# Joining the second pair's blocks in the last six places of the first scan instead of the last eight

### What is the reference?

```python
a_mat = jnp.where(strict, jnp.einsum('bhncd,bhnsd->bhncs', kb, k) * decay, 0.0) + jnp.eye(C)
sol = lax.linalg.triangular_solve(a_mat, rhs, left_side=True, lower=True, unit_diagonal=True)
u, w = sol[..., :Dv], sol[..., Dv:]
intra = jnp.einsum('bhncd,bhnsd->bhncs', q, k) * decay

def step(S, inp):                       # scanned over the chunks
    q_c, k_c, u_c, w_c, g_c, a_c = inp
    v_new = u_c - w_c @ S
    o = (q_c * jnp.exp(g_c)[..., None]) @ S + a_c @ v_new
    S = S * jnp.exp(g_last) + (k_c * jnp.exp(g_last - g_c)[..., None]).T @ v_new
    return S, o
```

### What does the change do?

```diff
     JOINS, todo_ = {}, [("T", a) for a in range(4)] + LEVELS
-    for i_, n_ in enumerate((2, 2, 3, 3, 3, 3, 2, 2)):
-        JOINS[i_ + 8], todo_ = todo_[:n_], todo_[n_:]
+    for i_, n_ in enumerate((2, 2, 4, 4, 4, 4)):
+        JOINS[i_ + 10], todo_ = todo_[:n_], todo_[n_:]
```

### Where does the old version spend its time?

How to read it: one execution, slowest core, us unless ns; L and a number is a source line. 1 busy time by engine, 2 the same in 40 slices (tenths; PEclk the granted TensorE clock), 3 DMA queues, 4 the chain that set the end, 5 groups by cost and what they waited for, 6 DMA issues and landing times.

```text
span 2779.2 us, 32975 instructions
## 1 busy us (share of the span) xinstructions
PE 2667.0 (96%) x13337; PEld 2144.6 (77%) x13337; DVE 1177.8 (42%) x1638; ACT 1057.4 (38%) x1556; POOL 1237.0 (45%) x714
## 2 busy tenths in 40 slices
PE   8999998988889999999999999899999999999997
PEld 6788875678868888878888777666788888788885
DVE  7575667665662222222222328677432222222223
ACT  5433346633544322223322324665442222332222
POOL 2222212653046554555555545311555455565554
PEclk9999998999989999999999999999999999999998
DMA  4224215441152223232222332000323223323331
GB/s 150 92 83 147 103 46 199 159 145 31 54 178 95 99 99 99 91 114 99 93 97 95 102 126 87 39 9 1 121 91 99 99 91 104 101 100 103 119 103 69
DMA packets 93304, 273.20 MB, mean 98 GB/s; under 512 B 25368, under 2 KB 25560, under 8 KB 93024
## 3 DMA queue, kind: packets, MB, share of 16 engines
q1 hardware_dynamic: 93152, 271.09, 28.7%
HBM read 240.05 MB, written 31.00 MB: 98 GB/s over the span
## 4 chain that ended last, share of the span: by engine, by line
PE 83%; DVE 7%; POOL 4%; ACT 3%; issue 1%; DMA 1%; SPq 0%; POOLq 0%; DVEq 0%; ACTq 0%
PE ps L363 24%; PE ps L364 23%; PE ps L365 23%; PE ps L921 2%; PE ps L885 2%; PE ps L901 2%; ACT t L379 2%; PE ps L519 1%; POOL t L1372 1%; POOL t L1369 1%; ACT t L984 1%; PE ps L1479 1%; DVE t L1035 1%; POOL t L440 1%; PE ps L1493 1%
## 5 line engine op out<-in xcount | busy, mean ns | idle before, releaser
L379 ACT ACTIVATE t<-t 128x1024 fp32r<-128x1024 f32 (+7 forms) x929 | 726.8, 825 | 1379.2 <-PE ps L365 637.1
L440 POOL TENSOR_TENSOR t<-t 128x1024 fp32r<-128x1024 f32 x356 | 861.7, 2425 | 859.4 <-ACT t L379 859.4
L363 PE MATMUL ps<-t 128*128 128x512 f32 (+1 forms) x3034 | 1197.1, 395 | 21.7 <-DVE t L559 10.0
L364 PE MATMUL ps<-t 128*128 128x512 f32 (+1 forms) x3034 | 1180.8, 389 | 0.0
L365 PE MATMUL ps<-t 128*128 128x512 f32 (+1 forms) x3034 | 1180.6, 389 | 0.0
L363 PEld LDWEIGHTS ps<-t 128*128 128x128 f32 x3034 | 571.8, 188 | 153.8 <-issue 35.5
L364 PEld LDWEIGHTS ps<-t 128*128 128x128 f32 x3034 | 571.9, 188 | 121.5 <-issue 6.5
L365 PEld LDWEIGHTS ps<-t 128*128 128x128 f32 x3034 | 571.7, 188 | 118.7
L2103 DVE SCALAR_TENSOR_TENSOR t<-ps,t 128x512 f32<-128x512 f32 x192 | 132.7, 691 | 314.1 <-PE ps L365 277.1
L2159 POOL TENSOR_TENSOR t<-t 128x512 fp32r<-128x512 f32 x84 | 108.8, 1295 | 332.3 <-ACT t L379 332.3
L2080 DVE TENSOR_TENSOR t<-ps,t 128x512 f32<-128x512 f32 x84 | 58.1, 692 | 396.6 <-PE ps L365 396.6
(11 more groups left out here) (168 smaller groups left out, 1871.1 us busy)
## 6 DMA issues: line engine op xcount, KB each, us to landing
t<-in_wts_dram SPq DMA_DIRECT2D x356, 512.0 KB, 3.5
t<-pj SPq DMA_DIRECT2D x39, 512.0 KB, 5.4
pj<-t SPq DMA_DIRECT2D x32, 512.0 KB, 2.7
t<-in_rpb_dram SPq DMA_DIRECT2D x8, 736.0 KB, 7.7
t<-in_xT_dram SPq DMA_DIRECT2D x8, 512.0 KB, 7.9
t<-grow_d SPq DMA_DIRECT2D x8, 512.0 KB, 8.5
t<-beta_d SPq DMA_DIRECT2D x8, 512.0 KB, 9.6
t<-in_xT_dram SPq DMA_DIRECT2D x16, 256.0 KB, 5.0
```

The source lines that it names most:

```text
L363: e.matmul(out, ah, bh, start=start, stop=False)
L364: e.matmul(out, ah, bl, start=False, stop=False)
L379: return e.activation(out, in_, fn, scale=scale)
L440: e.tensor_tensor(lo, raw_of(n), hi.bitcast(F), SUB).then_inc(*w_lo.up(n))
```

### How fast was the old version?

| | |
|---|---|
| time before, median of three runs | 2780.75 us |
| time of the profiled execution | 2780.97 us |
| its span in the profile | 2779.2 us |
| TensorE matmuls (PE), busy | 2667.0 us, 96% |
| VectorE (DVE), busy | 1177.8 us, 42% |
| ScalarE (ACT), busy | 1057.4 us, 38% |
| GpSimd (POOL), busy | 1237.0 us, 45% |

### What was predicted before the run?

TensorE's own order bounds the stretch after the landing, ScalarE its end. Terms -5.0 - 0.9 - 2.0 + 2.5 = -5.4 us, taken as -5.0 for friction, gave 2775.7 us, between 2771.5 and 2780.0; within 0.3% at 0.94.

### What happened to the run time?

The kernel needs nearly the same time, 0.18% less.

The changed kernel takes 2775.33 us, the median of 13 runs (2770.81 to 2781.17), against 2780.23 us for the kernel before, also 13 runs. The ratio is 0.9982, 95% interval 0.9975 to 0.9989, so the gain is 4.9 us, with 3.1 to 7.0 us inside the interval. That is within 0.3%, and clear of the noise.

The account below looks back on a forecast made before the run.

Parts of the forecast that it names:

- friction: Between joins packed four to a place: a little lost, so the summed -5.4 us was taken as -5.0.
- A step of 5.0 us moves into the wait, and the landing stays: First scan: one more step before the DMA wait, about 5.0 us into idle time; blocks still land at 663.46.
- The shorter gap may leave the clock up, 0.9 us counted: At the turns, 0.50 clock after the long gap: a short gap may save another 1.8 us, half counted.
- ScalarE's 7.11 us run of 24 scalings, behind which step 7 had waited, falls beside the products of place 15, about 2.0 us gained: End of first scan: run falls beside place 15's 7.2 us of products, taking about 2 us off step 7's 2.50 us wait.
- F2's scaling on ScalarE releases the second scan, and its wait grows by 2.5 us: Second scan's start: P3's and F2's scalings, 4.8 us, follow step 7's outputs; wait grows from 2.39 to about 5 us.
- the clock after that longer wait: At the second scan: a lower clock after its longer wait, named only as costing the gain's rest in the slower case.
- The way to a slower kernel, some 2789 us: ScalarE's 7.11 us run misses place 15, delays the whole second scan; lower clock costs the remaining gain; slower by over 0.3%: 0.02.

### Why was the prediction right?

The main cause of the gain: TensorE now runs one more step of the first scan while the second pair's blocks, inverted on GpSimd, are still being moved by DMA, a time in which it had stood idle. The idle time before the first turns (the transposes of those blocks, the first work that needs them) fell from 6.82 to 1.66 us, and the work behind the landing of the blocks shrank by 4.90 us, one step. With the packing of the change but the turns back at their old places the ratio to the kernel before was 1.0002 (0.9993 to 1.0011), and with the turns moved but the end of the scan packed as before it was 0.9976 (0.9967 to 0.9986); the change itself has 0.9982 (0.9975 to 0.9989).

The predicted 2775.7 us met the measured 2775.33 us, but the terms did not all hold. Between the landing of the blocks and the output projection the trace gives -3.8 us, where they added up to -5.4, cut to -5.0 for friction. That the total came within 0.4 us is partly luck: the interval of the measured gain runs from 3.1 to 7.0 us.

- *A step of 5.0 us moves into the wait, and the landing stays.* Right: 4.90 us, and the landing moved by 0.18 us. The program makes neither the inversion on GpSimd nor the transfers after it wait for the scan's steps.
- *The shorter gap may leave the clock up, 0.9 us counted.* Mis-sized: 0.38 us. After 1.66 us of idle time TensorE still fell to half speed in the turns (granted clock 0.66 and then 0.75 over 5.8 us, against 0.50 in the first 3.6 us before). Only with no gap at all, in a kernel with the turns one place later still than in the change, was the clock 1.00 throughout and the pair of turns 1.93 us long instead of 2.86. The Trainium skill, in "TensorE: Matmul & The Clock Gate", section "What's actually happening", says that the throttled state is the default and that activity releases it; the trace without a gap agrees, at 1.00. In the trace with the gap of 1.66 us the clock fell while TensorE was already busy again: 1.00 from 663.30 to 663.80 us and 0.50 from 664.30 to 667.30.
- *ScalarE's 7.11 us run of 24 scalings, behind which step 7 had waited, falls beside the products of place 15, about 2.0 us gained.* Right: the run lasts from 709.11 to 716.22 us, the units of place 15 from 709.47 to 717.09, and the wait in step 7 became 1.92 us shorter. The friction, counted at 0.4 us, is there too: place 15 cost 0.39 us more, as its last P is masked on VectorE behind F1's subtraction and scaling.
- *F2's scaling on ScalarE releases the second scan, and its wait grows by 2.5 us.* Right: 2.33 us. The profile names "issue" there, and VectorE's L1646 before, but L1646 ended at 720.48 + 1.22 = 721.70 us after the change, 2.5 us ahead of the release. What ended 0.10 us ahead of the release, in both kernels, were ScalarE's scalings: 719.34 + 4.77 = 724.11 us against a start at 724.21, and 726.33 + 2.44 = 728.77 against 728.87. The sixteen scalings had to wait for step 7's outputs, which stand ahead of them on the same engine. "PSUM — Partial Sum Buffer" of the Trainium skill, section "Engine vs sequencer instructions", calls ScalarE's queue strict FIFO; the trace agrees, as the outputs' row starts at 717.74 us and lasts 1.71, and the scalings' row starts behind it, at 719.34.
- *Left out of the sum: the clock after that longer wait.* The second scan's first step ran at 0.56 instead of 0.65 and took 5.53 us instead of 4.85, 0.68 us given back in this pair of traces. It had been named only as part of the way to a slower kernel. That the longer wait is its cause is not shown: after the same wait of 4.72 us the step took 4.79, 5.71 and 4.85 us in the traces of three kernels with the same end and the turns from places 8, 9 and 11 on (granted clock 0.66, 0.54 and 0.65), and with the turns moved and the end as before, after 2.39 us, 4.82.
- *The way to a slower kernel, some 2789 us.* The condition did not come about, as the 7.11 us run did overlap place 15. The price is also 1.1 us above its own terms: the whole gain lost and the run added give 2780.75 + 7.11 = 2787.9 us.

So the packing at the end gained nothing: -1.92 + 0.39 + 2.33 = +0.8 us by the two traces, and +1.5 us with the 0.68 us of clock. In the trace of the packing alone, with the turns at their old places, the first three terms came again (-1.92, +0.39 and +2.34), but not the fourth. That this trace is 1.44 us longer than the one before, so near to 1.5, is chance: 0.5 us of it is a longer half clock at the turns (granted 0.70 over 3.19 us, where the kernel before had 0.86 over 2.71), and some 0.2 us lie spread over the step without joins and the joins behind it. The timed interval of that kernel, some 2.5 us either way, resolves none of this.

### What carries over to other kernels?

When an in-order engine meets a wait for something that does not depend on it, count what independent work stands behind the wait in its program and move the wait back past it; the gain is the idle time that is filled. Here the kernel with no gap left gained some 1.7 us more by its trace, in which the turns ran at full clock. Beyond the place where the idle time reaches zero there is no more of it to fill; no run here moved the wait further. Look then at the engine one step behind: packing the same units into fewer places moved ScalarE's scalings behind step 7's outputs and handed back 2.33 us at the start of the second scan. Where the profile names "issue" or an engine long done, look for the queue whose work ended just before the release.

### What did the runs show of the hardware that was not expected?

After a gap of 1.66 us TensorE went on at full clock (1.00 from 663.30 to 663.80 us) and only then stood at half (0.50 from 664.30 to 667.30), busy all the while. That cost some 1.7 us (the clock missing from full, times the stretch: 0.34 x 2.86 + 0.25 x 2.93), as much as the gap. The same 2.50 us wait in step 7 was followed by a clock of 1.00 in the kernel before and of 0.76 over 7 us with the turns moved and the end as before, which cost 1.6 us. And a wait of 4.72 us ahead of the second scan, the same in four kernels, was followed by a first step of 4.79, 4.85, 5.53 or 5.71 us. So what a short gap costs beyond its length differed between executions, with one trace of each kernel, and the runs do not say what decides it.

The DMAs were not the same each time either: the store of the second pair's blocks took 4.60 us, up to the issue of the DMAs that wait for it, in the kernels before and after, and 3.27 us in a kernel with the new packing at the end and the turns at their old places. There the idle time before the turns was 5.48 us, where the kernel before, with the turns at the same places, had 6.82.
